# Order of two masked copies in the block inversion of the recurrent heads

## What was changed

In levels 1 to 5 VectorE copies the block first and the turned block behind it, both in the third slot of the level; the list that numbers VectorE's signals follows. In level 6 the only copy stands behind the second `yield` of the level.

```diff
-        inv_dve = flow("inv_dve", [(*c, n) for c in hp for n in ["MT", ("XT", 0), ("X", 0), "aq"] + L3(("XT", "X"))])
+        inv_dve = flow("inv_dve", [(*c, n) for c in hp for n in ["MT", ("XT", 0), ("X", 0), "aq"] + L3(("X", "XT"))])
...
             for n in LV:
                 b = MASKS[n]
                 yield
+                yield
                 if n < 6:
+                    v.wait_ge(inv_mm, k(("X", n)))
+                    v.do.copy_predicated(mixed(FB0, b), blocked(mk[:, n, :], b), blocked(bank(2), b)).then_inc(*inv_dve.tick(k(("X", n))))
                     v.wait_ge(inv_act, k(("Xb", n)))
                 else:
                     v.wait_ge(inv_mm, k(("XT", n)))
                 v.do.copy_predicated(mixed(BT, b), blocked(mk[:, n, :], b), blocked(Xb if n < 6 else bank(3), b)).then_inc(*inv_dve.tick(k(("XT", n))))
-                yield
                 if n < 6:
-                    v.wait_ge(inv_mm, k(("X", n)))
-                    v.do.copy_predicated(mixed(FB0, b), blocked(mk[:, n, :], b), blocked(bank(2), b)).then_inc(*inv_dve.tick(k(("X", n))))
                     yield
```

## The computation

```python
a_kk = jnp.where(strict, jnp.einsum('bhnic,bhnjc->bhnij', kb, kc) * gam, 0.0)
sol = lax.linalg.triangular_solve(a_kk + eye, rhs, left_side=True, lower=True,
                                  unit_diagonal=True)
...
def step(state, inp):
    qn, kn, un, wn, gn, aqk = inp
    v_new = un - jnp.einsum('bhck,bhkv->bhcv', wn, state)
    ...
```

## The kernel as it stood

| | |
|---|---|
| median of 3 runs | 3401.22 us (3398.41 to 3410.64) |
| the profiled execution | 3407.34 us, span 3405.5 us |
| TensorE matmul busy | 3172.8 us, 93% |
| VectorE busy | 1510.9 us, 44% |
| ScalarE busy | 1055.3 us, 31% |
| GpSimd busy | 366.0 us, 11% |
| chain of waits | TensorE 80%, VectorE 9%, ScalarE 7%, issue 2% |
| L1190, 80 copies with 128x512 from `Xb` | mean 877 ns |

### Profiler output for the unedited kernel

One profiled execution on the slowest core, in us unless ns is written; L12 is line 12 of the kernel. 1 busy time (PEld: TensorE's weight loads), 2 busy tenths in 40 slices (PEclk: granted clock), 3 DMA queues, 4 the chain that ended last, 5 costly groups with the idle time before them and its releaser, 6 DMA issues.

```text
span 3405.5 us, 38831 instructions
## 1 busy us (share of the span) xinstructions
PE 3172.8 (93%) x16207; PEld 2581.3 (76%) x16207; DVE 1510.9 (44%) x2112; ACT 1055.3 (31%) x2290; POOL 366.0 (11%) x433
## 2 busy tenths in 40 slices
PE   7999999988899998989989999999999999998997
PEld 4788878877787877877844688888888876777876
DVE  4465555666653122121113344444444567532452
ACT  3444343444433222222310133112112234213452
POOL 0122232232221000000000000000000011001111
PEclk9999999999999998988989999999999999997998
DMA  2211111111011101111261412111111220111010
GB/s 103 63 52 48 37 48 49 34 29 33 29 41 59 59 35 47 38 40 42 91 233 43 170 52 70 50 50 50 50 50 50 93 90 25 62 38 44 26 38 25
DMA packets 59313, 194.86 MB, mean 57 GB/s; under 512 B 7649, under 2 KB 15329, under 8 KB 49410
## 3 DMA queue, kind: packets, MB, share of 16 engines
q1 hardware_dynamic: 58272, 191.29, 16.4%
q10 hardware_dynamic: 866, 1.09, 0.1%
HBM read 158.37 MB, written 33.98 MB: 56 GB/s over the span
## 4 chain that ended last, share of the span: by engine, by line
PE 80%; DVE 9%; ACT 7%; issue 2%; DMA 1%; POOL 1%; SPq 0%; ACTq 0%; POOLq 0%; DVEq 0%
PE ps L2288 18%; PE ps L2290 17%; PE ps L2289 17%; PE ps L1987 5%; PE ps L2165 3%; PE ps L706 3%; PE ps L700 3%; PE ps L1663 2%; DVE ar L1096 2%; PE ps L3166 2%; PE ps L712 1%; PE ps L1628 1%; PE ps L743 1%; PE ps L737 1%; PE ps L3123 1%
## 5 line engine op out<-in xcount | busy, mean ns | idle before, releaser
L2288 PE MATMUL ps<-r,r 128*128 128x512 f32 (+2 forms) x2656 | 1056.8, 398 | 34.3 <-DVE r L228 6.1
L2290 PE MATMUL ps<-r,r 128*128 128x512 f32 (+2 forms) x2656 | 1006.1, 379 | 0.0
L2289 PE MATMUL ps<-r,r 128*128 128x512 f32 (+2 forms) x2656 | 1005.1, 378 | 0.0
L2288 PEld LDWEIGHTS ps<-r,r 128*128 128x128 f32 x2656 | 515.8, 194 | 128.9 <-issue 19.1
L2290 PEld LDWEIGHTS ps<-r,r 128*128 128x128 f32 x2656 | 512.8, 193 | 95.5
L2289 PEld LDWEIGHTS ps<-r,r 128*128 128x128 f32 x2656 | 515.6, 194 | 82.0 <-issue 5.1
L2288 PE MATMUL ps<-r 128*128 128x512 f32 x512 | 199.7, 390 | 0.8 <-DVE r L2281 0.8
L2290 PE MATMUL ps<-r 128*128 128x512 f32 x512 | 199.2, 389 | 0.0
L2289 PE MATMUL ps<-r 128*128 128x512 f32 x512 | 199.2, 389 | 0.0
L2538 DVE TENSOR_TENSOR ar<-ar,ps 128x512 f32<-128x512 f32 x224 | 150.9, 685 | 92.2 <-PE ps L2290 92.1
L1987 PE MATMUL ps<-ar 128*128 128x512 f32 x384 | 170.9, 604 | 8.6 <-DMA ar<-sc_o 6.6
(11 more groups left out here) (319 smaller groups left out, 4287.9 us busy)
## 6 DMA issues: line engine op xcount, KB each, us to landing
ar<-wst SPq DMA_DIRECT2D x76, 1024.0 KB, 4.9
ar<-wst SPq DMA_DIRECT2D x52, 512.0 KB, 3.6
ar<-x SPq DMA_DIRECT2D x16, 512.0 KB, 9.3
ar<-sc_g SPq DMA_DIRECT2D x32, 256.0 KB, 4.7
sc_h<-ar SPq DMA_DIRECT2D x32, 256.0 KB, 2.1
sc_x<-ar SPq DMA_DIRECT2D x16, 512.0 KB, 2.7
ar<-sc_x SPq DMA_DIRECT2D x16, 512.0 KB, 4.3
sc_b<-ar SPq DMA_DIRECT2D x24, 260.0 KB, 2.0
```

The lines of the kernel that those rows point to most:

```text
L2288: t.do.matmul(o, l[0], r[0], start=first, stop=False)
L2289: t.do.matmul(o, l[0], r[1], start=False, stop=False)
L2290: return t.do.matmul(o, l[1], r[0], start=False, stop=last)
```

## A guess before measuring

TensorE was taken to set the pace in the recurrent stage. From 3401 us, 15 us boundary loss plus 3 us later steps less 5 us gain made 3414, shaded to 3412 us, range 3400 to 3426 eight times in ten.

## Timing with the edit

The edit hardly moved the run time (+0.33%).

| | before | changed |
|---|---|---|
| median | 3404.22 us (8 runs, 3398.41 to 3413.90) | 3417.12 us (8 runs, 3409.43 to 3422.05) |
| the profiled execution | 3407.34 us, span 3405.5 us | 3413.75 us, span 3411.9 us |

The ratio is 1.0033, with a 95% interval from 1.0017 to 1.0048: the change costs 6 to 16 us. Stretches of the two traces say more. In the changed kernel L1189 is the copy of the block and L1193 that of the turned block (L1194 and L1190 before).

The account below looks back on a forecast made before the run.

Parts of the forecast that it names:

- The copy slips out of its slot: Level 6, part's end: with 22 yields used up, the turned block's last copy runs when `walk` drains, after part 1 behind L1157.
- The old wait before the recurrence step's second product: Boundary after part 1: the 2.6 us wait at L737 moves ahead of L731, which needs the late copy, and grows.
- The price of that: Boundaries after part 1: L737 follows at about 493.1 instead of 490.87; 2.2 us lost at each of seven, 15 us.
- Recurrence steps behind the pair come later: VectorE's recurrence steps behind the two copies come later by up to one copy; 3 us lost.
- The block's earlier copy wins 5 us: Block inversion levels: of TensorE's 10.6 us in 18 waits for L1194, the part spent behind L1190 goes; 5 us won.
- the turned block's copy, put at 0.73 to 1.33 us: Length the prediction gave VectorE's copy at L1190, which the change moves behind the copy at L1194.
- The sum: Whole kernel: 3401 + 15 + 3 - 5 = 3414 us, shaded to 3412 since some recurrence steps hide their share.
- The rival: Earlier copies win nearly all of 10.6 us, drained copy hides at most boundaries: 3393 us; no chance of its own given.

## Looking back

### Why the prediction was right in its sum and wrong in its terms

The measured 12.9 us are a loss of about 19 us less a gain of about 9 us. The main cause of the loss: at the end of every second part, VectorE's last masked copy was issued behind a product that waits for ScalarE's tanh, and the first matmul of TensorE's next recurrence step (L731) needs that copy. TensorE waited 4.2 us there at each of seven boundaries. The gain: in levels 1 to 5 TensorE waits less for the copy of the block itself (10.6 us before, 4.7 us with the new order). With the last copy's move alone the kernel took 3426.99 us against 3407.24 us of before (ratio 1.0055); with everything of the change but that move it took 3397.25 us (0.9972). Putting the copy one place further forward, ahead of that product, brought 3395.49 us.

- **The copy slips out of its slot, because the generator has used its yields by then.** Right: the trace shows it behind the product at all seven boundaries.
- **The old wait before the recurrence step's second product (L737, 17.5 us in nine waits) moves ahead of its first (L731) and grows.** Right: it fell to 1.4 us, and 29.9 us in eight waits came up at L731. The prediction put L731 2.03 us behind the start of the product; it came 1.92 us behind it.
- **The price of that, 2.2 us at a boundary, 15 us in all.** Mis-sized: the move alone cost 20 us by the medians, 19 us by its ratio (interval 15 to 23 us). The extra waits make 13.8 us of it (29.9 and 1.4 against 17.5). So the forecast was near what the waits add; the further 5 us or so aren't in them. The prediction reckoned with the full clock, 2.0 us from L731 to L737, and the changed kernel's trace has 2.78 us there at the boundary near 496 us, with projection matmuls of 0.63 us that take 0.40 us elsewhere. That a lower clock makes up the rest fits the runs but isn't shown: in the stage the kernels with and without the late copy, both in the new order, are busy 912.3 and 911.6 us, while with the old order it is 920.6 and 907.5 us.
- **Recurrence steps behind the pair come later, 3 us.** This step failed: the waits at L737 for VectorE's part of the recurrence step (L1207) are 17.5 us before and with the new order in the levels alone. No other wait of TensorE in the stage grew by more than 0.6 us with that order either.
- **The block's earlier copy wins 5 us.** Mis-sized: the new order in levels 1 to 5 alone is worth 9.5 us (interval 6 to 13 us). The waits of TensorE's matmuls for that copy (at L700) fell by 5.9 us (10.6 to 4.7 us), near the forecast, and those of its weight loads there, which overlap with them, by 9.8 us (20.8 to 11.0 us). In the eight stretches of a part 0, where the granted clock is 1.00 in every trace, the order wins 4.5 to 5 us. In the seven of a part 1 between them TensorE's idle time is 2.9 us shorter (44.2 against 47.1 us). That makes some 8 us, an estimate. One reading behind the forecast was off: the turned block's copy, put at 0.73 to 1.33 us, took up to 1.88 us in the trace of the kernel before.
- **The sum.** The forecast of 13 us for the change itself, 3412 us with a little taken off, agrees with the measured 12.9 us because the errors cancel: 15 + 3 - 5 was forecast, while the parts measured alone are 19 + 0 - 9.5 by their ratios, and the whole change is 11 us by its own. The right total is in part luck. The rival, that the copy hides at most boundaries, was wrong at all seven; that the gain in the levels was underrated was its true half.

### What to carry to other kernels

When an instruction is moved in a schedule built from slots, count where it lands at the end of the schedule: in the steady levels the new order saved time, and the one copy of each part that fell past the last slot cost twice that. What mattered in VectorE's queue here was not early or late but ahead of or behind the next instruction that waits for another engine. And a reorder that is half good can be kept: with the last copy back in its slot, or ahead of the product that waits, the kernel took 0.3% less than before.

### What the runs showed of the hardware

Matmuls often ran slower for some microseconds behind a wait of TensorE. At the seven boundaries behind a part 1 the projection matmuls before the wait took 0.40 us. Behind the 4.20 us waits of the two kernels with the late copy some took 0.63 us at all seven, behind the 2.24 to 2.60 us waits at three of seven in the kernel before and at five of seven with the last copy in its slot. 0.63 us is the lower of the two levels of the clock, 1.2 GHz, and 0.40 us the upper, 2.4 GHz. The Trainium skill (TensorE: Matmul & The Clock Gate, "What's actually happening") has the clock fall to 1.2 GHz when TensorE idles and come back to 2.4 GHz with work; the trace agrees in direction.

What this costs can't be read from one trace against another. The boundary near 629 us, from one part's first transpose to the next one's, with a wait of 2.25 us, before:

```profile
564.43:629.18 64.75, 58.43 (x352) 50.62 (x353) 36.07 (x55) 29.75 (x83) 21.97 (x19) 0.97 0.17 51
```

with 2.25 us and the last copy in its slot:

```profile
560.77:628.45 67.68, 61.35 (x353) 53.17 (x353) 35.28 (x55) 29.78 (x83) 20.98 (x19) 0.92 0.18 50
```

with 4.20 us in the changed kernel:

```profile
571.42:640.69 69.27, 60.99 (x352) 52.76 (x353) 35.36 (x55) 29.65 (x83) 20.95 (x19) 0.93 0.16 48
```

and with 4.20 us and only the last copy late:

```profile
576.18:642.90 66.72, 58.44 (x353) 50.66 (x354) 36.20 (x55) 29.80 (x83) 22.60 (x19) 0.97 0.17 50
```

The same matmuls are busy for 58.4 us at a granted clock of 0.97 or for some 61.2 us at 0.92 to 0.93, and each occurs with the short wait and with the long one. In the idle time the longer wait shows every time: 8.28 us in both kernels with the late copy against 6.32 and 6.33 us.

Most of the spread between runs goes with the clock. The kernel before took 3399.83 us at a mean granted clock of 0.967 and 3411.98 us at 0.963. Among runs at 0.964, the kernel before has 3405.94 to 3408.57 us, that with only the last copy behind 3419.59 and 3421.65 us, that with the last copy in its slot 3398.31 and 3399.82 us. So at an equal clock the late copy costs about 13 us, what its waits add, and the rest of its 20 us came with runs at 0.961 and 0.962, which the kernel before had in none of its 13. No experiment held the clock, so whether the late copy lowers it stays open.

One difference stays open. In the traces of the two faster kernels the stretch from 80 to 123 us after the start, ahead of the first copies that the change touches, ran at a granted clock of 1.00, in the other three at 0.88, and the stage began some 4 us earlier. One trace of each can't tell whether that is chance, and so whether some of the 9.5 us that the order in the levels is worth by the times has another source. In the traces of the kernel before and of the one with the last copy in its slot 10.1 us lie between the spans, 4.6 of them ahead of the stage, 1.7 in it and 3.8 behind it, where nothing was changed.
